# Log and exp table loaded ahead of the output loop, and the first unit's expert picks decoded and gathered in two halves of eight

## The chip, the cores and the metric

The kernel runs on one core of a Trainium2 chip. A core has a matrix engine (PE), a vector engine (DVE), a scalar engine (ACT), a general engine (POOL, which here only issues DMAs), a sync engine (SP, which also only issues DMAs) and 16 DMA engines that all queues share. Each engine works through its own list of instructions in order, and the engines wait for each other at semaphores. The metric is device time in microseconds (us) for one execution; less is better.

## The reference, cut to what matters

The model is a trunk of two layers on 256 tokens with 1024 features. Each layer has a mixer half (two kinds of attention, gates, an output projection) and a PEER half. The change lies where the mixer half ends and in the PEER half:

```python
x = x + gate1 * (merged @ w_out[l])
h2 = rms_norm(x, norm2_g[l]) * (1.0 + scale2) + shift2
x = x + gate2 * peer_ffn(h2, ...)

def peer_ffn(h, w_q, sub_keys, u, v):          # u, v: 16384 x 1024 each, per layer
    q = (h @ w_q).reshape(B, S, 8, 2, 128)
    sk = einsum('bshpd,hpnd->bshpn', q, sub_keys)       # 128 scores, twice per head
    top_s, top_i = lax.top_k(sk, 16)
    cand_s = top_s[..., 0, :, None] + top_s[..., 1, None, :]      # 256 sums
    cand_i = top_i[..., 0, :, None] * 128 + top_i[..., 1, None, :]
    best_s, best_pos = lax.top_k(cand_s.reshape(..., 256), 16)
    expert_idx = take_along_axis(cand_i, best_pos)
    gates = softmax(best_s)
    act = gelu(einsum('tkd,td->tk', take(u, expert_idx), h))      # 128 experts per token
    return einsum('tk,tkd->td', gates * act, take(v, expert_idx))
```

Every token reads 128 rows of u and of v in each layer: 256 tokens x 128 experts x 8 KB, which is 268 MB per layer.

## The kernel before, in words

**Mixer half.** Weights come in chunks of 512 KB. SP loads a chunk into one of four raw buffers as soon as the chunk that was in it has been split. ACT makes the rounded high part (L420), DVE the low part (L427), and PE multiplies (L448). The output projection is a loop over 8 chunks, written out on each engine: PE multiplies, DVE adds the result to x, ACT squares it (L795), and PE sums the squares over the features. `root` on ACT (L802) then takes the inverse root of the mean square as exp(-0.5 ln(.)); ahead of it stands a load of the activation table with ln and exp (L805). DVE scales x, ACT and DVE make the two parts of the new source h2.

**Query chunks and scores.** 16 chunks (M_WQ + 0 to M_WQ + 15, here query chunk 0 to 15) give the queries of 8 heads. After each second chunk PE multiplies with the sub-keys (L697), ACT stores the scores. The splits run three chunks ahead of the products.

**Picks on DVE.** A unit is one head for one block of 128 tokens, so there are 16 units with 16 picks each. For a unit DVE finds the best 16 of 128 scores twice (`subkey_topk`), forms 256 sums and finds their best 16 (`pair_topk`), and turns the positions into expert numbers (`topk_record`). The hardware finds eight maxima at a time: `top16` is MAX, MAX_INDEX, MATCH_REPLACE, MAX, MAX_INDEX. `topk_record` splits each position into row and column, compares them with 0 to 15 (512 elements), multiplies by the keys, sums up, and so gets both key numbers; three small instructions make the expert number. The whole chain of unit 0 stands in DVE's list between the split of query chunk 4 and that of query chunk 5, by the table `TOPK_WQ`. `d.link` marks an instruction and waits for it before the next; `d.mark` only marks it.

**Gathers.** POOL issues one indirect DMA for each pick of a unit (128 rows of 8 KB, 1.05 MB, L1425), 256 per layer, in order. It waits for `index_done` at each 16th pick, and before each gather for its buffer: 14 buffers, of which 8 are free from the start. Picks 8 to 11 take the buffers of picks 0 to 3 once PE has used them, which stands in PE's list behind query chunk 11 (`PICKS_WQ`). Picks 12, 13, 18, 19 take weight buffers that the last query chunks free, and picks 20 and 21 wait for `h2tok_done`, which PE signals after its last work of this stage (L680). From then on a buffer comes free whenever PE has added a pick (L707). DVE takes the dot product of each landed row with h2 (L1220), ACT applies gelu and makes a diagonal matrix of the weight (L895), and PE adds the weighted row (L707).

Of the kernel before, what the change touches and what calls it, by code (L numbers as in the profile page):

```python
# [35 lines left out]
U32 = mybir.dt.uint32  # L36
ACT = mybir.ActivationFunctionType
ALU = mybir.AluOpType
AX = mybir.AxisListType

P = 128
# [61 lines left out]
UNITS = 16  # L103
PICKS = 16
# [108 lines left out]
def build(nc, depth, consts, stream, ada, ada_pairs, subkeys, params, xT, cB, pos, final_g, pairs, outT):  # L213
    with ExitStack() as ctx:
# [92 lines left out]
        def col(base, n=1):  # L307
            return big[:, base:base + n]
# [43 lines left out]
        def top(base, n):  # L352
            return col(B_TK + base, n)
# [433 lines left out]
        def _(act):  # L787
# [13 lines left out]

            def root(norm):  # L802

                if norm % 2 == 0 or norm == 1:
                    act.preload_act_table_set("natural_log_exp_and_others")  # L805
                act.wait_ge(ssq_done, norm)
                inverse_root(0 if norm % 2 == 0 or norm == 1 else P, T).then_inc(rms_done, 1)
# [94 lines left out]
            for L in range(depth):  # L902
# [58 lines left out]
                for k in range(KD):  # L961
                    if k < KD - 1:
                        act.wait_ge(hs_read, nth(L, 2 * (KD - 1), KD - 1 + k + 1))
                    else:
                        chunk_used(act, L, M_BR + N_BR - 1)
                    act.wait_ge(pg_free, nth(L, N_BR + N_OUT, 2 + k + 1))
                    nc_act.activation(hs[:, 0, k * T:(k + 1) * T], col(B_MG + k * T, T),
                                      ACT.Copy).then_inc(src_hi, 1)
                for c in range(N_OUT):
                    act_high(act, L, M_OUT + c + AHEAD)  # L970
                    if c:
                        out_square(L, c - 1)
# [59 lines left out]
        def _(dve):  # L1032
# [104 lines left out]
            def pair_out(L, p):  # L1137
                dve.wait_ge(av_done, nth(L, PAIRS, p + 1))
                v.tensor_copy(col(B_Y + p * T, T), yac[:, 2 + p % 2, 0:T]).then_inc(y_taken, 1)

            def top16(values, cut, best, index):

                d.link(v.max(best[:, 0:8], values))
                d.mark(v.max_index(index[:, 0:8], best[:, 0:8], values))
                d.link(v.match_replace(cut, best[:, 0:8], values, LOWEST))
                d.link(v.max(best[:, 8:16], cut))
                d.link(v.max_index(index[:, 8:16], best[:, 8:16], cut))

            def scores_in(L, h):

# [4 lines left out]
                top16(col(B_SKV + 256 * i + p * P, P), top(K_CUT, P), top(K_VAL + 16 * p, 16),  # L1155
                      top(K_REC + 16 * p, 16).bitcast(U32))

            def pair_topk(i):

                cand = top(K_CAND, 256)  # L1160
                shape = [P, 16, 16]
                d.link(v.tensor_tensor(cand.rearrange("p (a b) -> p a b", a=16),
                                       top(K_VAL, 16).unsqueeze(2).to_broadcast(shape),
                                       top(K_VAL + 16, 16).unsqueeze(1).to_broadcast(shape), ALU.add))
                pos_ = top(K_POS, 16).bitcast(U32)
                top16(cand, top(K_CCUT, 256), top(K_BEST8, 16), pos_)

            def topk_record(L, i):

                pos_ = top(K_POS, 16).bitcast(U32)  # L1170
                rec = top(K_RECS, 64)
                d.mark(v.tensor_copy(top(K_BEST + 16 * i, 16), top(K_BEST8, 16)))
                d.mark(v.tensor_scalar(top(K_REC + 32, 16).bitcast(U32), pos_, 4, None, ALU.logical_shift_right))
                d.link(v.tensor_scalar(top(K_REC + 48, 16).bitcast(U32), pos_, 15, None, ALU.bitwise_and))
                d.mark(v.tensor_copy(rec, top(K_REC, 64).bitcast(U32)))
                v.tensor_scalar(col(Q_NEG + i), top(K_BEST8, 1), -1.0, None, ALU.mult).then_inc(topk_done, 1)
                d.join()
                eq = top(K_CAND, 512).rearrange("p (c r a) -> p c r a", c=2, a=16)
                places = rec[:, 32:64].rearrange("p (c r) -> p c r", c=2)
                keys = rec[:, 0:32].rearrange("p (c a) -> p c a", c=2)  # L1180
                shape = [P, 2, 16, 16]
# [3 lines left out]
                d.link(v.tensor_reduce(top(K_PRES, 32).rearrange("p (c r) -> p c r", c=2), eq, AX.X, ALU.add))  # L1185
                d.link(v.tensor_scalar(top(K_PRES, 16), top(K_PRES, 16), 128.0, float(L * EXPERTS), ALU.mult, ALU.add))
                d.link(v.tensor_tensor(top(K_PRES, 16), top(K_PRES, 16), top(K_PRES + 16, 16), ALU.add))
                v.tensor_copy(col(Q_IDX + 16 * i, 16).bitcast(U32), top(K_PRES, 16)).then_inc(index_done, 1)

            def topk_part(L, i, part):  # L1190

                if part < 2:
                    subkey_topk(i, part)
                elif part == 2:
                    pair_topk(i)
                else:
                    topk_record(L, i)
# [197 lines left out]
        @block.gpsimd  # L1395
        def _(pool):
            g = nc.gpsimd
            for L in range(depth):
                def load_ada(a):

                    n = L * N_ADA + a
                    if n >= SA:
                        pool.wait_ge(ada_free, n - SA + AP)
                    pool.dma_start(adab(a % SA, AP * CH), ada_pairs[n // AP, :, :]).then_inc(  # L1404
                        ada_in[a // AP % AB], 16)

                if L == 0:

                    pool.wait_ge(first_ada_in[KD - 1], 32)
                for a in range(0, ada_columns(L), AP):  # L1410
                    load_ada(a)

                def gather(n):

                    r = SLOT_OF[n]
                    before = USES[r].index(n) - 1
                    if before >= 0:
                        pool.wait_ge(slot_done, L * SLOTS + USES[r][before] + 1)
                    elif RING_BIG <= r < RING_BIG + W:

                        pool.wait_ge(chunk_done, (L + 1) * SPLITS + r - RING_BIG + 1)
                    elif r >= RING_BIG + W:

                        pool.wait_ge(h2tok_done, L * TT + TT)
                    g.indirect_dma_start(row(L, n), None, pairs,  # L1425
                                         bass.IndirectOffsetOnAxis(ap=col(Q_IDX + n).bitcast(U32), axis=0)).then_inc(
                        row_in[SLOT_OF[n]], 16)

                for n in range(SLOTS):
                    if n % PICKS == 0:  # L1430
                        pool.wait_ge(index_done, L * UNITS + n // PICKS + 1)
                    gather(n)


# [71 lines left out]
```

## Time and profile before

| what | value |
|---|---|
| median of 3 runs | 1798.13 us (1798.08 to 1798.93) |
| the profiled execution | 1795.46 us, its span 1793.7 us |
| mean granted TensorE clock | 0.949 of full speed |
| busy | PE 1479.3 us (82%), DVE 1331.2 us (74%), ACT 576.5 us (32%), POOL 513.5 us (29%) |
| HBM read | 661.01 MB |
| chain that ended last | DMA 44%, PE 38%, DVE 12% |

The span is from the first to the last instruction; 1.76 us of the profiled execution lie around it. The chain that ended last is followed back from the last instruction: at each step to what released it, or to the instruction before it on its engine. PE is busy most of the time, but a busy PE is not a full one, and in the long gather phases it waits for rows. Layer 0 takes the first 910 us, layer 1 the rest; in each the gather phase is the last 650 us.

### The profile page before, as it was taken

The page shows a single profiled execution, that of the slowest core. Times are in us where ns is not written, and L with a number is a line of the kernel's source. Part 1 is how long each engine was busy: PE and PEld are TensorE (multiplying, and loading weights), DVE is VectorE, ACT ScalarE, POOL GpSimd, SP SyncE. Part 2 cuts the span into 40 slices and gives each one's busy share as a digit, 9 for nine tenths or more (in the row PEclk, how much of TensorE's full clock was granted, in tenths as well). Part 3 has the DMA queues.
Part 4 walks back from the last instruction along what each step waited for, and adds up shares of the span by engine and source line. Part 5 has one row for each costly group of instructions (what it writes and reads, how often), then busy time and mean ns, then how long its engine had stood idle before and what let it go on. Part 6 is the DMA issues. An engine that isn't in the chain of part 4 may idle for free.

```text
span 1793.7 us, 17889 instructions
## 1 busy us (share of the span) xinstructions
PE 1479.3 (82%) x6040; PEld 883.9 (49%) x6040; DVE 1331.2 (74%) x3073; ACT 576.5 (32%) x1285; POOL 513.5 (29%) x556
## 2 busy tenths in 40 slices
PE   2999899878778787777799998997788878778787
PEld 2999896323333233333378998853333323333333
DVE  7898897876777777675579886986777676777554
ACT  3565542222222212221246655331222222221222
POOL 0000024433434333333200000343433433333330
PEclk8999999998999999999999999999988999898989
DMA  9877869999999999999967763999999999999995
GB/s 382 272 263 259 297 268 421 421 421 421 422 421 422 421 421 422 421 420 421 422 232 257 251 202 110 391 419 421 421 421 421 421 422 421 421 421 422 422 421 232
DMA packets 102619, 663.24 MB, mean 370 GB/s; under 512 B 11776, under 2 KB 11904, under 8 KB 31488
## 3 DMA queue, kind: packets, MB, share of 16 engines
q0 software_dynamic: 79488, 578.85, 78.6%
q1 hardware_dynamic: 23040, 83.26, 13.2%
q8 instruction: 48, 0.79, 0.2%
q14 instruction: 43, 0.35, 0.1%
HBM read 661.01 MB, written 1.05 MB: 369 GB/s over the span
## 4 chain that ended last, share of the span: by engine, by line
DMA 44%; PE 38%; DVE 12%; ACT 2%; issue 2%; SPq 1%; POOL 0%; DVEq 0%; ACTq 0%
DMA late<-pairs,big 24%; DMA big<-pairs,big 19%; PE yac L707 16%; PE acc L448 10%; PE pg L448 5%; DVE late L1220 2%; DVE big L1220 1%; PE acc L574 1%; PE acc L601 1%; DVE wsp L427 1%; DVE big L1078 1%; ACT big L895 1%; DMA big<-ada 1%; PE yac L670 1%; PE yac L697 1%
## 5 line engine op out<-in xcount | busy, mean ns | idle before, releaser
L707 PE MATMUL yac<-big 128*128 128x512 f32 x1216 | 601.2, 643 | 180.4 <-ACT big L895 180.4
L707 PEld LDWEIGHTS yac<-big 128*128 128x128 f32 x1216 | 239.9, 203 | 520.2 <-issue 271.0
L707 PE MATMUL yac<-late,big 128*128 128x512 f32 x832 | 402.7, 626 | 69.6 <-ACT big L895 69.6
L1425 POOL DMA_INDIRECT big<-pairs,big x304 | 294.3, 968 | 576.5 <-PE yac L707 464.2
L707 PEld LDWEIGHTS yac<-late,big 128*128 128x128 f32 x832 | 165.1, 202 | 298.1 <-issue 198.3
L1425 POOL DMA_INDIRECT late<-pairs,big x208 | 197.6, 950 | 293.7 <-PE yac L707 265.9
L448 PE MATMUL acc<-hs,wsp 128*128 128x256 f32 x2016 | 258.2, 286 | 4.4 <-DVE wsp L427 4.4
L1220 DVE CUSTOM_DVE_ANT_0 big<-big,acc 128x1024 f32<-128x1024 f32 x148 | 179.9, 1220 | 110.0 <-DMA big<-pairs,big 109.1
L886 ACT ACTIVATE big<-big 128x4 f32<-128x4 f32 (+1 forms) x138 | 28.3, 205 | 707.9 <-DVE big L1220 707.9
L448 PEld LDWEIGHTS acc<-hs,wsp 128*128 128x128 f32 x2016 | 245.7, 191 | 11.5 <-issue 10.7
L1220 DVE CUSTOM_DVE_ANT_0 big<-big,pg 128x1024 f32<-128x1024 f32 x156 | 187.8, 1219 | 81.8 <-DMA big<-pairs,big 80.5
L895 ACT ACTIVATE big<-con,big 128x128 f32<-128x128 f32 x512 | 164.7, 390 | 231.4 <-DVE big L1235 224.8
L1220 DVE CUSTOM_DVE_ANT_0 late<-late,acc 128x1024 f32<-128x1024 f32 x108 | 131.2, 1220 | 88.0 <-DMA late<-pairs,big 87.5
L427 DVE TENSOR_TENSOR wsp<-raw,wsp 128x1024 fp32r<-128x1024 f32 x132 | 160.5, 1221 | 23.5 <-ACT wsp L420 22.8
L420 ACT ACTIVATE wsp<-raw 128x1024 fp32r<-128x1024 f32 x132 | 138.6, 1055 | 118.6 <-PE acc L448 58.6
L1220 DVE CUSTOM_DVE_ANT_0 late<-late,pg 128x1024 f32<-128x1024 f32 x100 | 120.8, 1219 | 60.9 <-DMA late<-pairs,big 60.5
L1404 POOL DMA_DIRECT2D big<-ada_pairs x40 | 21.4, 537 | 369.6 <-DVE big L1078 337.2
L1078 DVE CUSTOM_DVE_ANT_0 big<-big 128x1024 f32<-128x1024 f32 x96 | 116.3, 1219 | 10.5 <-DMA big<-ada_pairs 6.1
L448 PE MATMUL pg<-hs,wsp 128*128 128x256 f32 x768 | 96.4, 286 | 5.8 <-DVE hs L1072 5.8
L448 PEld LDWEIGHTS pg<-hs,wsp 128*128 128x128 f32 x768 | 93.6, 192 | 7.0 <-issue 6.5
L824 ACT ACTIVATE big<-acc 128x256 f32<-128x256 f32 x92 | 34.3, 373 | 76.6 <-PE acc L448 64.6
L574 PE MATMUL acc<-hs,wsp 128*128 128x256 f32 x128 | 23.2, 357 | 24.5 <-ACT hs L813 24.5
(137 smaller groups left out, 1093.0 us busy)
## 6 DMA issues: line engine op xcount, KB each, us to landing
raw<-stream SPq DMA_DIRECT2D x132, 512.0 KB
big<-ada_pairs POOLq DMA_DIRECT2D x40, 1024.0 KB, 7.2
big<-ada SPq DMA_DIRECT2D x16, 512.0 KB, 13.4
big<-pairs,big POOLq DMA_INDIRECT x304, 21.3
late<-pairs,big POOLq DMA_INDIRECT x208
big<-subkeys SPq DMA_DIRECT2D x2, 1024.0 KB, 13.0
x<-xT SPq DMA_DIRECT2D x1, 1024.0 KB, 10.0
con<-consts SPq DMA_DIRECT2D x1, 706.0 KB, 4.4
```

The costliest lines, as they stand in the source:

```text
L420: nc.scalar.activation(split(L, m, 0, 0, CH), raw[:, nth(L, SPLITS, m) % RAW, :], ACT.Copy).then_inc(hi_done, 1)
L427: nc.vector.tensor_tensor(split(L, m, 1, 0, CH), raw[:, nth(L, SPLITS, m) % RAW, :], split(L, m, 0, 0, CH).bitcast(F32), ALU.subtract).the ...
L448: mm = pe.matmul(out, split(L, m, a, k * P, (k + 1) * P), hs[:, b, k * T:(k + 1) * T], start=(k == k0 and n == 0), stop=(k == k1 - 1 and n ...
L574: pe.matmul(outs[c], split(L, m + c, a, k * P, (k + 1) * P), hs[:, 0, k * T:(k + 1) * T], start=(k == 0 and n == 0), stop=False)
L707: mm = pe.matmul(yac[:, 2 * t + w, :], diag(n), row(L, n)[:, D + w * 512:D + (w + 1) * 512], start=(n % (SLOTS // TT) == 0), stop=(n % (SL ...
L824: nc_act.activation(dst, acc[:, e % 2, 0:T], ACT.Copy).then_inc(acc_free, 1)
L886: nc_act.activation(col(Q_ACT + n, end - n), col(Q_DOT + n, end - n), ACT.Gelu).then_inc(gelu_done, 1)
L895: nc_act.activation(diag(n), ident, ACT.Copy, scale=col(Q_ACT + n)).then_inc(diag_done, 1)
L1078: return v.tensor_tensor_reduce(w, w, cact, 1.0, 0.0, ALU.mult, ALU.add, out)
L1220: ins = v.tensor_tensor_reduce(row(L, n)[:, 0:D], row(L, n)[:, 0:D], h2, 1.0, 0.0, ALU.mult, ALU.add, col(Q_DOT + n))
L1404: pool.dma_start(adab(a % SA, AP * CH), ada_pairs[n // AP, :, :]).then_inc(ada_in[a // AP % AB], 16)
L1425: g.indirect_dma_start(row(L, n), None, pairs, bass.IndirectOffsetOnAxis(ap=col(Q_IDX + n).bitcast(U32), axis=0)).then_inc(row_in[SLOT_OF[ ...
```

## The change

`root` no longer loads the ln and exp table for the second norm of a layer; ACT loads it after it has made the high part of the output projection's source, ahead of that projection's loop. For unit 0, DVE finds the best eight sums, decodes these eight positions and signals `index_done`, and only then takes the other eight out, decodes them and signals again. POOL waits for the first signal at pick 0 and for the second at pick 8; `index_done` now counts 17 per layer. The decode makes the expert number with one instruction in the place of three; the layer's offset is added to the keys instead, which is one more instruction in layer 1. The copy of the best scores and the negated maximum (`topk_done`) stand behind the decode.

```diff
             def root(norm):
-                if norm % 2 == 0 or norm == 1:
+                if norm == 1:
                     act.preload_act_table_set("natural_log_exp_and_others")
...
                                       ACT.Copy).then_inc(src_hi, 1)
+                act.preload_act_table_set("natural_log_exp_and_others")
                 for c in range(N_OUT):
                     act_high(act, L, M_OUT + c + AHEAD)
...
+            def top8(values, best, index):
+                d.link(v.max(best, values))
+                return v.max_index(index, best, values)
...
+            def decode(L, i, r0, r1, scratch, keys_too):
+                n = r1 - r0
+                pos_ = top(K_POS + r0, n).bitcast(U32)
+                d.mark(v.tensor_scalar(top(K_REC + 32 + r0, n).bitcast(U32), pos_, 4, None, ALU.logical_shift_right))
+                d.link(v.tensor_scalar(top(K_REC + 48 + r0, n).bitcast(U32), pos_, 15, None, ALU.bitwise_and))
+                if keys_too:
+                    d.link(v.tensor_copy(top(K_RECS, 64), top(K_REC, 64).bitcast(U32)))
+                    if L:
+                        base = top(K_RECS + 16, 16)
+                        d.link(v.tensor_scalar(base, base, float(L * EXPERTS), None, ALU.add))
+                else:
+                    d.link(v.tensor_copy(top(K_RECS + 32, 32), top(K_REC + 32, 32).bitcast(U32)))
...
-                d.link(v.tensor_scalar(top(K_PRES, 16), top(K_PRES, 16), 128.0, float(L * EXPERTS), ALU.mult, ALU.add))
-                d.link(v.tensor_tensor(top(K_PRES, 16), top(K_PRES, 16), top(K_PRES + 16, 16), ALU.add))
-                v.tensor_copy(col(Q_IDX + 16 * i, 16).bitcast(U32), top(K_PRES, 16)).then_inc(index_done, 1)
+                d.link(v.tensor_reduce(top(K_PRES, 2 * n).rearrange("p (c r) -> p c r", c=2), eq, AX.X, ALU.add))
+                v.scalar_tensor_tensor(col(Q_IDX + 16 * i + r0, n).bitcast(U32), top(K_PRES, n), 128.0,
+                                       top(K_PRES + n, n), ALU.mult, ALU.add).then_inc(index_done, 1)
...
+            def first_unit(L):
+                pos_ = top(K_POS, 16).bitcast(U32)
+                cand, best = pair_sums(), top(K_BEST8, 16)
+                d.link(top8(cand, best[:, 0:8], pos_[:, 0:8]))
+                decode(L, 0, 0, 8, K_CCUT, True)
+                d.join()
+                d.link(v.match_replace(top(K_CCUT, 256), best[:, 0:8], cand, LOWEST))
+                d.link(top8(top(K_CCUT, 256), best[:, 8:16], pos_[:, 8:16]))
+                decode(L, 0, 8, 16, K_CAND, False)
+                best_kept(0)
...
                 for n in range(SLOTS):
-                    if n % PICKS == 0:
-                        pool.wait_ge(index_done, L * UNITS + n // PICKS + 1)
+                    if n == 0:
+                        pool.wait_ge(index_done, L * (UNITS + 1) + 1)
+                    elif n == 8 or n % PICKS == 0:
+                        pool.wait_ge(index_done, L * (UNITS + 1) + n // PICKS + 2)
                     gather(n)
```

DVE's list in layer 0 from the positions of unit 0 to the split of query chunk 5, before (L1175 copies keys and positions, L1182 to L1185 are the 512-element decode, L1188 is what POOL waits for):

```order
L1172 COPY big<-big 128x16 [waits dve_step]
L1173 TENSOR_SCALAR big<-big 128x16
L1174 TENSOR_SCALAR big<-big 128x16
L1175 CAST big<-big 128x64 [waits dve_step]
L1176 TENSOR_SCALAR big<-big 128x1
L1182 TENSOR_TENSOR big<-big,con 128x512 [waits dve_step]
L1184 TENSOR_TENSOR big<-big 128x512 [waits dve_step]
L1185 TENSOR_REDUCE big<-big 128x32 [waits dve_step]
L1186 TENSOR_SCALAR big<-big 128x16 [waits dve_step]
L1187 TENSOR_TENSOR big<-big 128x16 [waits dve_step]
L1188 CAST big<-big 128x16 [waits dve_step]
L427 TENSOR_TENSOR wsp<-raw,wsp 128x1024 [waits hi_done] x3
```

The same place on DVE after the change, from the first MAX_INDEX on the sums to the second one (L1197 is what POOL waits for):

```order
L1145 MAX_INDEX big<-big 128x8 [waits dve_step]
L1180 TENSOR_SCALAR big<-big 128x8 [waits dve_step]
L1181 TENSOR_SCALAR big<-big 128x8
L1183 CAST big<-big 128x64 [waits dve_step]
L1193 TENSOR_TENSOR big<-big,con 128x256 [waits dve_step]
L1195 TENSOR_TENSOR big<-big 128x256 [waits dve_step]
L1196 TENSOR_REDUCE big<-big 128x16 [waits dve_step]
L1197 SCALAR_TENSOR_TENSOR big<-big 128x8 [waits dve_step]
L1218 MATCH_REPLACE big<-big 128x256 [waits dve_step]
L1144 MAX big<-big 128x8 [waits dve_step]
L1145 MAX_INDEX big<-big 128x8 [waits dve_step]
```

Behind these rows a second decode of the same length follows, then the copy, the negation and the three splits. The MATCH_REPLACE, MAX and MAX_INDEX of the second eight have moved from before the first signal to behind it.

ACT's list in layer 0 at the end of the output loop, before: the table load stands between the last square and the logarithm (L799), which waits for PE's sum.

```order
L420 ACTIVATE wsp<-raw 128x1024 [waits chunk_done,landed0]
L795 ACTIVATE big<-x 128x256 [waits pg_free] x2
L805 ACT_TABLE_LOAD
L799 ACTIVATE big<-yac,con 128x256 [waits ssq_done]
L800 ACTIVATE big<-big 128x256 [waits act_step]
```

ACT's list after the change, at the head of the output loop, where the load now stands; between L795 and L799 there is none any more.

```order
L967 ACTIVATE hs<-big 128x256 [waits pg_free,hs_read] x7
L967 ACTIVATE hs<-big 128x256 [waits pg_free,chunk_done]
L969 ACT_TABLE_LOAD
L420 ACTIVATE wsp<-raw 128x1024 [waits chunk_done,landed1]
L420 ACTIVATE wsp<-raw 128x1024 [waits chunk_done,landed2]
```

The load has moved by the eight high parts and eight squares of the loop.

## Rows read from the trace of the kernel before

**Rows 1.** The page: the chain that ended last, by engine.

```profile
DMA 44%; PE 38%; DVE 12%; ACT 2%; issue 2%; SPq 1%; POOL 0%; DVEq 0%; ACTq 0%
```

**Rows 2.** Busy time by stretch (start:end, length; last three: clock, DMA share, GB/s).

```profile
core 0: us, PE busy (x) PEld busy (x) DVE busy (x) ACT busy (x) POOL busy (x), PEclk, DMA share, GB/s
255.00:900.00 645.00, 514.28 (x1318) 234.24 (x1317) 456.79 (x1144) 154.04 (x404) 237.97 (x251) 0.95 1.01 421
240.00:304.00 64.00, 60.33 (x425) 52.12 (x424) 53.85 (x147) 24.27 (x47) 23.44 (x21) 1.00 0.94 383
1120.00:1180.00 60.00, 58.35 (x408) 50.33 (x408) 50.45 (x137) 22.56 (x42) 22.37 (x20) 1.00 0.97 392
```

**Rows 3.** Timeline of POOL, gathers 0, 8, 20 of each layer (start, length, idle before).

```profile
243.16 1.71 POOL L1425 DMA_INDIRECT big<-pairs,big  x1 [10.23 <-DVE big L1188]
...
272.77 0.94 POOL L1425 DMA_INDIRECT big<-pairs,big  x1 [17.16 <-PE yac L707]
...
303.26 0.94 POOL L1425 DMA_INDIRECT late<-pairs,big  x1 [4.27 <-PE acc L680]
...
1120.15 1.71 POOL L1425 DMA_INDIRECT big<-pairs,big  x1 [83.96 <-DVE big L1188]
...
1149.75 0.94 POOL L1425 DMA_INDIRECT big<-pairs,big  x1 [17.14 <-PE yac L707]
...
1180.25 0.94 POOL L1425 DMA_INDIRECT late<-pairs,big  x1 [4.27 <-PE acc L680]
```

**Rows 4.** Busy time by stretch as in Rows 2, short stretches where transfers thin out.

```profile
1150.00:1152.00 2.00, 2.00 (x6) 0.87 (x5) 1.75 (x4) 0.00 (x0) 1.22 (x2) 1.00 0.97 328
...
1182.00:1184.00 2.00, 2.00 (x6) 0.93 (x5) 2.00 (x5) 0.00 (x0) 1.15 (x2) 1.00 0.94 373
...
902.00:904.00 2.00, 2.00 (x6) 0.94 (x5) 0.93 (x4) 0.60 (x2) 0.00 (x0) 1.00 0.07 29
```

**Rows 5.** Timeline of ACT and PE around the root of layer 0.

```profile
220.01 1.28 ACT L805 ACT_TABLE_LOAD   x1
221.30 0.47 ACT L799 ACTIVATE big<-yac,con 128x256 f32<-128x256 f32 x1
...
220.04 0.70 PE L527 MATMUL yac<-big,con 128*128 128x256 f32 x2 [0.30 <-ACT big L795]
223.43 5.40 PE L574 MATMUL acc<-hs,wsp 128*128 128x256 f32 x32 [2.69 <-ACT hs L813]
```

**Rows 6.** Timeline of ACT early in the output loop of layer 0.

```profile
196.72 1.06 ACT L420 ACTIVATE wsp<-raw 128x1024 fp32r<-128x1024 f32 x1 [2.23 <-PE pg L448]
```

**Rows 7.** Timeline of DVE, unit 0 of layer 0, from the sums on.

```profile
236.69 0.43 DVE L1162 TENSOR_TENSOR big<-big 128x256 f32<-128x256 f32 x1
237.15 0.43 DVE L1143 MAX8 big<-big 128x8 f32<-128x256 f32 x1
...
239.00 0.09 DVE L1147 MATCH_VALUE_LOAD big<-big 128x8 f32 x1
...
239.53 0.17 DVE L1172 COPY big<-big 128x16 f32<-128x16 f32 x1
...
239.89 0.20 DVE L1175 CAST big<-big 128x64 f32<-128x64 uint32 x1
...
240.12 0.69 DVE L1182 TENSOR_TENSOR big<-big,con 128x512 f32<-128x512 f32 x1
...
242.50 0.17 DVE L1187 TENSOR_TENSOR big<-big 128x16 f32<-128x16 f32 x1
242.71 0.17 DVE L1188 CAST big<-big 128x16 uint32<-128x16 f32 x1
242.79 3.49 DVE L427 TENSOR_TENSOR wsp<-raw,wsp 128x1024 fp32r<-128x1024 f32 x3
```

**Rows 8.** Timeline of PE, query chunks 5 and 6 of layer 0.

```profile
244.16 5.99 PE L448 MATMUL acc<-hs,wsp 128*128 128x256 f32 x48 [2.19 <-DVE wsp L427]
```

**Rows 9.** Busy time by stretch as in Rows 2, behind the root of layer 0.

```profile
224.00:226.00 2.00, 2.00 (x11) 2.00 (x11) 2.00 (x6) 2.00 (x7) 0.00 (x0) 0.50 0.17 70
```

More of the change, by code:

```diff
@@ L1139, in pair_out @@
                 v.tensor_copy(col(B_Y + p * T, T), yac[:, 2 + p % 2, 0:T]).then_inc(y_taken, 1)
+            def top8(values, best, index):
+                d.link(v.max(best, values))
+                return v.max_index(index, best, values)
             def top16(values, cut, best, index):
-                d.link(v.max(best[:, 0:8], values))
-                d.mark(v.max_index(index[:, 0:8], best[:, 0:8], values))
+                d.mark(top8(values, best[:, 0:8], index[:, 0:8]))
                 d.link(v.match_replace(cut, best[:, 0:8], values, LOWEST))
-                d.link(v.max(best[:, 8:16], cut))
-                d.link(v.max_index(index[:, 8:16], best[:, 8:16], cut))
+                d.link(top8(cut, best[:, 8:16], index[:, 8:16]))
             def scores_in(L, h):
@@ L1156, in subkey_topk, with pair_sums @@
                       top(K_REC + 16 * p, 16).bitcast(U32))
-            def pair_topk(i):
+            def pair_sums():
                 cand = top(K_CAND, 256)
@@ L1164, in pair_topk @@
                                        top(K_VAL + 16, 16).unsqueeze(1).to_broadcast(shape), ALU.add))
+                return cand
+            def pair_topk(i):
                 pos_ = top(K_POS, 16).bitcast(U32)
[L1166 to L1181, printed above, removed]
@@ new lines, in pair_topk @@
+                top16(pair_sums(), top(K_CCUT, 256), top(K_BEST8, 16), pos_)
+            def decode(L, i, r0, r1, scratch, keys_too):
[10 more added lines that the diff above has]
+                    d.link(v.tensor_copy(top(K_RECS + 32, 32), top(K_REC + 32, 32).bitcast(U32)))
+                eq = top(scratch, 32 * n).rearrange("p (c r a) -> p c r a", c=2, a=16)
+                places = top(K_RECS + 32, 32).rearrange("p (c r) -> p c r", c=2)[:, :, r0:r1]
+                keys = top(K_RECS, 32).rearrange("p (c a) -> p c a", c=2)
+                shape = [P, 2, n, 16]
@@ L1184, in topk_record, with best_kept @@
                 d.link(v.tensor_tensor(eq, eq, keys.unsqueeze(2).to_broadcast(shape), ALU.mult))
-                d.link(v.tensor_reduce(top(K_PRES, 32).rearrange("p (c r) -> p c r", c=2), eq, AX.X, ALU.add))
-                d.link(v.tensor_scalar(top(K_PRES, 16), top(K_PRES, 16), 128.0, float(L * EXPERTS), ALU.mult, ALU.add))
-                d.link(v.tensor_tensor(top(K_PRES, 16), top(K_PRES, 16), top(K_PRES + 16, 16), ALU.add))
-                v.tensor_copy(col(Q_IDX + 16 * i, 16).bitcast(U32), top(K_PRES, 16)).then_inc(index_done, 1)
+                d.link(v.tensor_reduce(top(K_PRES, 2 * n).rearrange("p (c r) -> p c r", c=2), eq, AX.X, ALU.add))
+                v.scalar_tensor_tensor(col(Q_IDX + 16 * i + r0, n).bitcast(U32), top(K_PRES, n), 128.0,
+                                       top(K_PRES + n, n), ALU.mult, ALU.add).then_inc(index_done, 1)
+            def best_kept(i):
+                d.mark(v.tensor_copy(top(K_BEST + 16 * i, 16), top(K_BEST8, 16)))
+                v.tensor_scalar(col(Q_NEG + i), top(K_BEST8, 1), -1.0, None, ALU.mult).then_inc(topk_done, 1)
+                d.join()
+            def topk_record(L, i):
+                decode(L, i, 0, 16, K_CAND, True)
+                best_kept(i)
+            def first_unit(L):
[3 more added lines that the diff above has]
+                decode(L, 0, 0, 8, K_CCUT, True)
+                d.join()
+                d.link(v.match_replace(top(K_CCUT, 256), best[:, 0:8], cand, LOWEST))
+                d.link(top8(top(K_CCUT, 256), best[:, 8:16], pos_[:, 8:16]))
+                decode(L, 0, 8, 16, K_CAND, False)
+                best_kept(0)
             def topk_part(L, i, part):
@@ L1193, in topk_part @@
                     subkey_topk(i, part)
+                elif i == 0:
+                    if part == 2:
+                        first_unit(L)
                 elif part == 2:
```

## The prediction, made before the changed kernel was timed

> **What bounds the kernel now.** I read the page's chain first: DMA has 44% of it and PE 38% [rows 1]. Then the busy time by stretch. From 255 to 900 us the 16 DMA engines are busy without a gap (share 1.01) and move 421 GB/s [rows 2]; the gather phase of layer 1 looks the same once it has begun. A gather is 1.05 MB, so 256 of them take 256 x 2.49 = 637 us per layer, and nothing that PE, DVE or ACT do inside that phase moves its end as long as the DMA engines always have a gather to work on. So the end of a layer is the time at which the DMA engines become busy for good, plus a fixed amount of bytes. This change touches only the ramp: when the first gathers start, and whether the engines run dry after them.
>
> The ramp has three gates, read from POOL's timeline. Gather 0 waits for DVE's expert numbers (243.16 us in layer 0, 1120.15 in layer 1). Gathers 1 to 7 follow at once. Gather 8 waits until PE has used pick 0 (272.77, 1149.75), and gather 20 until PE has done its last work of the stage (303.26, 1180.25) [rows 3]. Between gates 0 and 20 PE has nearly no pause: 60.33 of 64 us busy, and 2.19 of the missing 3.67 us are one stall [rows 2, 8]. So gates 8 and 20 stand in a PE-bound stretch, and only gate 0 belongs to DVE.
>
> **How much backlog the DMA engines have at gates 8 and 20.** From 240 to 304 us they moved 64 x 383 = 24.5 MB [rows 2]. Up to gather 19 there are 20 gathers (20.97 MB) and, by the code, 9 weight chunks of 0.52 MB (seven of the query chunks, two of the next layer), 25.7 MB. So 1.2 MB are left at 304 us, 2.8 us of work, and the engines would run dry at 306.8. Gather 20 is issued at 303.26 and a gather's data begin some 2.8 us after its issue (my estimate: the one issued at 1180.25 ends the thin stretch of 1182 to 1184), so at 306.1: 0.7 us to spare. For gather 8 the same sum (12.55 MB moved up to 275.6, of 8.39 + 4.72 = 13.1) leaves 1.35 us to spare. In layer 1 there are two weight chunks less. By 1180 us 60 x 392 = 23.5 MB of 24.6 MB are moved, the engines run dry at 1182.7, and gather 20's data come at 1183.05: nothing to spare. The rows show it: 373 GB/s in 1182 to 1184, and 328 GB/s at 1150 to 1152, behind gather 8 [rows 4]. So in layer 1 the mean DMA engine already waits at both PE gates.
>
> **The change part by part.**
> **Table load.** It takes 1.28 us from 220.01, and the logarithm starts at 221.30. PE's sum, which it also waits for, ends at 220.74 [rows 5]. Without the load it starts at about 220.74: gain 0.56 us on everything behind it, in each layer. In its new place ACT waits 2.23 us for PE before its next high part [rows 6], which hides 1.28 us; without that cover it would cost 1.28 us and make this part a loss of 0.7.
> The Trainium skill, page "ScalarE: Activation LUTs", section "What ACT_TABLE_LOAD costs", gives about 2.66 us for a switch, load and drain together. By that the logarithm could not have started before 222.6, and the gain would be 1.9 us. The trace does not agree: 1.28 us and the next instruction right behind it [rows 5]; the measurement decides.
>
> **First signal of unit 0.** Before, from the sums at 236.69 to the end of L1188 at 242.88 [rows 7]. Now, start to start: sums 0.46, MAX 0.47, MAX_INDEX 0.53, the shift and the mask 0.28, the copy of 64 0.24, three 256-element instructions at 0.46 each (a 256-element one has 0.43 in the row, a 512-element one 0.69) 1.38, and the last small one 0.17: 3.53 us instead of 6.19. Gain 2.66 us; in layer 1 one small instruction more (0.21, as between 242.50 and 242.71), gain 2.45. With the table load, gather 0 starts 3.22 us earlier in layer 0 and 3.01 in layer 1.
>
> **The whole of unit 0 on DVE.** Before 6.10 us from the sums to the splits at 242.79. Now the 3.45 us above, less overlap, are followed by MATCH_REPLACE 0.50, MAX 0.47, MAX_INDEX 0.53, shift and mask 0.28, copy 0.22, 1.38, and copy and negation 0.30: 7.1 us. So the splits start 1.0 us later, in layer 1 1.2 us. Queued behind them on DVE are the splits of query chunks 5, 6 and 7, and PE stands still for the first of them: it waited 2.19 us for exactly this instruction [rows 8]. It has no other slack, so the extra time goes straight into PE's path. Net of the table load, PE's gates 8 and 20 come **0.46 us later in layer 0 and 0.67 us later in layer 1**. The shorter decode of the other units saves 0.28 us each in layer 0 and 0.07 in layer 1, on a DVE that waits for rows there: nothing.
>
> **Sum.** Layer 1 first: its mean DMA engine waits at gates 8 and 20 already, so starting gather 0 earlier only makes it dry earlier, and the gate is 0.67 us later: **+0.7 us**. If instead its engines never ran dry, the layer would gain 3.0. I take the first, since the dips in rows 4 show the waiting. Layer 0: the mean engine has 0.7 us to spare at gate 20, the gate comes 0.46 later, so it can win 0.2 us of the 3.2. But the phase ends with the last of the 16 engines, not with the mean one: at 902 to 904 us the share is 0.07, one engine of sixteen still working alone [rows 4]. An engine that is late at gate 20 has more backlog and runs dry less. The ends are 0.2 and 3.2 us; no row tells which engine is late at the gate, so I take the middle, **1.6 us of gain**. Together 0.7 - 1.6 = -0.9 us: the profiled execution would go from 1795.46 to 1794.6. It lay 2.67 us under the median of the runs; with the same distance the median is **1797.2 us**.
>
> **The rivals.**
> **A, the start decides.** If the last engine is never dry in either layer, the whole 3.2 + 3.0 us stay: 1791.9. For it speaks the lone late engine at 902 us; against it that all engines thin out at gate 8 of layer 1.
> **B, PE's clock falls in the longer stall.** The granted clock was 0.50 in 224 to 226 us (1.2 GHz), after PE had waited 2.69 us for the root [rows 5, 9]; after 2.19 us at 244 it stayed at 1.00. The change makes the second stall about 3.2 us. If the clock falls there as after the root, a stretch like the one at half speed costs up to 1.7 us (27 matmuls at 0.125 us more). PE's gates then come 2.2 us later in layer 0, of which 0.7 are spare, and 2.4 in layer 1: 1.5 + 2.4 = +3.9, so 1802.0, slower by 0.22%. It decides from the point at which the stall is as long as the root's.
> The Trainium skill, page "TensorE: Matmul & The Clock Gate", section "What's actually happening", says that the clock is halved by how idle PE has been of late and that this does not start with the program; by it both this rival and the next can happen in one run and not in another.
> **C, the clock no longer falls behind the root.** The wait of 2.69 us shrinks to 2.13, less than the stall that left the clock up. Then the 32 matmuls take 4.0 us instead of 5.40 (48 took 5.99 at full clock [rows 8]), so 1.4 us per layer for all three gates: 1797.2 - 2.8 = 1794.4.
> **D, the gathers crowd out the weights.** Started earlier, they share the DMA engines with query chunks 9 to 11 from the first moment. The same bytes are moved, so PE waits at most about 1 us per layer: 1799.2.
>
> **How the numbers follow.** A measurement of this kernel tells about 0.2%, 3.6 us, from no change: faster is below 1794.5, slower above 1801.7. Chances: the forecast 0.60 (its own range 1795.5 to 1799.0), A 0.10, B 0.06, C 0.10, D 0.10, anything else 0.04. Faster comes from A and a part of C, 0.13; slower from B and what is left, 0.06; within 0.2% 0.81. The range leaves out most of A and the end of B: 1793.5 to 1800.5.
>
> **What would show it.** Gather 0 should be issued at about 240 us and its like 880 us later, but gathers 8 and 20 at 273.2 and 303.7, later than before, with PE's stall at query chunk 5 at 3.2 us in the place of 2.19 and the one before it at 2.1 in the place of 2.69. Between gathers 7 and 8 of layer 0 a dip under 400 GB/s should appear that was not there, and layer 1's should be wider. Wrong would be: gates 8 and 20 earlier than before, a clock at 0.5 behind query chunk 5, or a gather phase that ends 3 us earlier in each layer.

## The result, and the profile after

The changed kernel takes 1802.83 us (median of 16 runs, 1798.60 to 1805.90), the kernel before 1798.79 us on the same chips (16 runs, 1796.11 to 1804.01). The ratio is 1.0018, 95% interval 1.0011 to 1.0026: **slower by 0.18%**, 3.2 us by the ratio and 4.0 by the medians. 1797.2 us were forecast, with a range up to 1800.5, so the time is outside it. The profiled execution took 1803.44 us (span 1801.4).

The clearest reading is PE's timeline at query chunk 5 of both layers (start, length; in brackets the idle time before and its releaser). They answer [rows 8], and the last row is the last set of additions of layer 0.

```profile
223.18 5.67 PE L574 MATMUL acc<-hs,wsp 128*128 128x256 f32 x32 [2.17 <-ACT hs L813]
...
245.39 8.37 PE L448 MATMUL acc<-hs,wsp 128*128 128x256 f32 x48 [3.40 <-DVE wsp L427]
...
1126.14 8.33 PE L448 MATMUL acc<-hs,wsp 128*128 128x256 f32 x48 [3.62 <-DVE wsp L427]
...
899.06 12.26 PE L707 MATMUL yac<-big 128*128 128x512 f32 x24 [2.82 <-ACT big L895]
```

In layer 0 the same 48 matmuls took 5.99 us before, behind a stall of 2.19 us; the timeline of the kernel before has the same in layer 1:

```profile
1121.15 5.98 PE L448 MATMUL acc<-hs,wsp 128*128 128x256 f32 x48 [2.19 <-DVE wsp L427]
```

The stall is 1.21 us longer in layer 0 (1.43 in layer 1), and the work behind it 2.4 us longer in both. The busy time by stretch of the changed kernel gives the reason: behind the stall the granted clock is 0.50, which is 1.2 of 2.4 GHz. In the same view the third and fourth row show the DMA engines going dry ahead of gather 8 (last three columns: clock, DMA share, GB/s).

```profile
core 0: us, PE busy (x) PEld busy (x) DVE busy (x) ACT busy (x) POOL busy (x), PEclk, DMA share, GB/s
246.00:248.00 2.00, 2.00 (x11) 2.00 (x11) 1.97 (x5) 0.00 (x0) 1.70 (x2) 0.50 0.98 397
1128.00:1130.00 2.00, 2.00 (x11) 2.00 (x11) 1.86 (x10) 0.00 (x0) 1.70 (x2) 0.50 0.94 340
274.00:276.00 2.00, 2.00 (x9) 1.04 (x8) 1.97 (x3) 0.65 (x2) 0.00 (x0) 1.00 0.05 20
1156.00:1158.00 2.00, 2.00 (x6) 0.81 (x5) 2.00 (x4) 0.00 (x0) 0.40 (x1) 1.00 0.00 0
240.00:304.00 64.00, 60.12 (x405) 52.09 (x404) 53.69 (x149) 21.05 (x41) 23.01 (x20) 0.95 0.92 365
1120.00:1180.00 60.00, 56.38 (x374) 48.56 (x373) 54.46 (x152) 19.84 (x39) 20.70 (x19) 0.94 0.85 341
```

POOL's timeline has gathers 0, 8 and 20 of layer 0, and then of layer 1; they answer [rows 3].

```profile
240.49 0.98 POOL L1461 DMA_INDIRECT big<-pairs,big  x1 [7.81 <-DVE big L1197]
...
276.89 0.94 POOL L1461 DMA_INDIRECT big<-pairs,big  x1 [24.01 <-PE yac L707]
...
306.88 0.94 POOL L1461 DMA_INDIRECT late<-pairs,big  x1 [4.27 <-PE acc L680]
...
1121.24 0.98 POOL L1461 DMA_INDIRECT big<-pairs,big  x1 [81.42 <-DVE big L1197]
...
1157.60 0.94 POOL L1461 DMA_INDIRECT big<-pairs,big  x1 [23.97 <-PE yac L707]
...
1187.59 0.94 POOL L1461 DMA_INDIRECT late<-pairs,big  x1 [4.27 <-PE acc L680]
```

In layer 0 gather 0 goes out 2.67 us earlier than before, gather 8 4.12 later and gather 20 3.62 later. Layer 1 is best read from its own start, the 32 matmuls of L574 (914.53 us before, 918.00 after): gather 0 is 2.38 us earlier, gather 8 4.38 later, gather 20 3.87 later, and the rest of the span is 4.2 us longer (1801.4 - 918.0 against 1793.7 - 914.53). The other edits did what they say. In ACT's timeline the table load has gone into the output loop, and the logarithm waits for PE's sum alone; in DVE's timeline the first half of unit 0 ends with L1197 and the splits begin at 244.02, where they began at 242.79 [rows 5, 7].

```profile
193.83 1.28 ACT L969 ACT_TABLE_LOAD   x1
...
221.05 0.47 ACT L799 ACTIVATE big<-yac,con 128x256 f32<-128x256 f32 x1 [0.79 <-PE yac L527]
```

```profile
236.71 0.43 DVE L1166 TENSOR_TENSOR big<-big 128x256 f32<-128x256 f32 x1
...
240.04 0.17 DVE L1197 SCALAR_TENSOR_TENSOR big<-big 128x8 uint32<-128x8 f32 x1
...
244.02 3.50 DVE L427 TENSOR_TENSOR wsp<-raw,wsp 128x1024 fp32r<-128x1024 f32 x3
```

### The profile page after: what moved, and what is told of

Its sections match the earlier page's. It is cut to its first block, busy times and chain, and to the rows that moved or that the text cites. A ratio compares the mean times of both kernels' runs of the same rounds, so it can differ in the third digit from the quotient of the medians.

```text
span 1801.4 us, 17889 instructions
## 1 busy us (share of the span) xinstructions
PE 1491.4 (83%) x6040; PEld 890.1 (49%) x6040; DVE 1330.6 (74%) x3039; ACT 577.0 (32%) x1285; POOL 513.8 (29%) x556
## 4 chain that ended last, share of the span: by engine, by line
DMA 46%; PE 37%; DVE 12%; ACT 2%; issue 2%; SPq 1%; POOL 0%; DVEq 0%; ACTq 0%
DMA late<-pairs,big 24%; DMA big<-pairs,big 21%; PE yac L707 14%; PE acc L448 11%; PE pg L448 5%; DVE late L1256 2%; DVE big L1256 1%; PE acc L574 1%; PE acc L601 1%; DVE big L1079 1%; DVE wsp L427 1%; DVE big L1145 1%; ACT big L895 1%; DVE big L1144 1%; DMA big<-ada 1%
## 5 line engine op out<-in xcount | busy, mean ns | idle before, releaser
L448 PE MATMUL acc<-hs,wsp 128*128 128x256 f32 x2016 | 262.9, 289 | 7.0 <-DVE wsp L427 7.0
L448 PEld LDWEIGHTS acc<-hs,wsp 128*128 128x128 f32 x2016 | 250.4, 195 | 14.1 <-issue 13.3
L1144 DVE MAX8 big<-big 128x8 f32<-128x128 f32 (+1 forms) x192 | 64.9, 338 | 5.1 <-DVE big L1383 0.4
L1145 DVE FIND_INDEX8 big<-big 128x8 uint32<-128x128 f32 (+1 forms) x192 | 63.3, 330 | 0.0
```

Source lines behind the costliest of these rows:

```text
L448: mm = pe.matmul(out, split(L, m, a, k * P, (k + 1) * P), hs[:, b, k * T:(k + 1) * T], start=(k == k0 and n == 0), stop=(k == k1 - 1 and n ...
L1144: d.link(v.max(best, values))
L1145: return v.max_index(index, best, values)
```

## The experiments

Ratios are to the kernel before on the same chip, with their 95% intervals; the runs come from three chips, so kernels on different chips are best compared by their ratios. The time given for a kernel is its median; rows are from one profiled execution of it.

**One half of the change at a time.** First the table load alone moved:

```diff
-                if norm % 2 == 0 or norm == 1:
+                if norm == 1:
                     act.preload_act_table_set("natural_log_exp_and_others")
...
+                act.preload_act_table_set("natural_log_exp_and_others")
                 for c in range(N_OUT):
```

> The kernel before with the table load alone moved ahead of the output loop; the first unit as before. Theory 1 (the longer stall at query chunk 5 lets PE's clock fall, and this makes the change slow): the stall here keeps its 2.2 us, the root is 0.5 us shorter per layer, so about 1 us under the kernel before. Theory 2 (the early gathers crowd out the weights): the same, about -1 us. Neither theory expects this part to cost anything; if it is slower than before by 1 us or more, the table load is the cause.

1797.52 us, ratio 0.9996 (0.9987 to 1.0005). Then all the rest of the change, with the table load where it was:

> The changed kernel with the table load back at the root: only the split first unit and the shorter decode. Both theories expect all of the loss here, and 1 us more for the missing table gain: about +4 us against the kernel before, with 48 matmuls of query chunks 5 and 6 at 8.4 us instead of 6.0.

1803.09 us, ratio 1.0029 (1.0019 to 1.0040). The loss is in the divided unit 0. That the table load takes a little of it back is what the medians say; its own interval takes in no effect. (The profiled execution of the second kernel took 1810.34 us, far above its median.) PE's timeline of the first of the two had a surprise, the unchanged stall of 2.19 us with a fallen clock behind it, in both layers:

```profile
245.01 7.48 PE L448 MATMUL acc<-hs,wsp 128*128 128x256 f32 x48 [2.19 <-DVE wsp L427]
...
1122.15 7.48 PE L448 MATMUL acc<-hs,wsp 128*128 128x256 f32 x48 [2.19 <-DVE wsp L427]
```

**The second half behind the splits.** The changed kernel, but DVE takes the second eight of unit 0 (from MATCH_REPLACE on) behind the splits of query chunks 5 to 7:

```diff
-TOPK_WQ = ((1, 0, 0), (1, 0, 1), (1, 0, 2), (1, 0, 3), (4, 1, 0), ...
+TOPK_WQ = ((1, 0, 0), (1, 0, 1), (1, 0, 2), (4, 0, 3), (4, 1, 0), ...
...
                 decode(L, 0, 0, 8, K_CCUT, True)
                 d.join()
+
+            def second_half(L):
...
                     if part == 2:
                         first_unit(L)
+                    else:
+                        second_half(L)
```

> The changed kernel, but the second eight picks of unit 0 are taken out and decoded behind the splits of query chunks 5, 6 and 7 instead of ahead of them. Gather 0 still starts as early as in the changed kernel. Theory 1: PE's stall at query chunk 5 nearly goes, the clock stays at 2.4 GHz, gathers 8 and 20 are issued about 6 us earlier than in the changed kernel and 2.5 us earlier than before: 3 to 6 us under the kernel before. Theory 2: the gathers are as early and crowd the weights as much, so the time stays at +2 to +4 us.

**1793.44 us, ratio 0.9974 (0.9965 to 0.9983)**: faster than both kernels. Gather 0 is as early as in the changed kernel (240.54 us), PE has no stall, and gathers 8 and 20 come at 271.55 and 301.54 us. PE's and POOL's timelines:

```profile
240.83 1.05 PE L697 MATMUL yac<-big 128*128 128x128 f32 x8
241.64 6.00 PE L448 MATMUL acc<-hs,wsp 128*128 128x256 f32 x48
```

```profile
271.55 1.52 POOL L1468 DMA_INDIRECT big<-pairs,big  x1 [18.64 <-PE yac L707]
...
301.54 0.94 POOL L1468 DMA_INDIRECT late<-pairs,big  x1 [4.27 <-PE acc L680]
```

**The clock alone.** The changed kernel with 24 matmuls in PE's stall whose results nobody reads:

```diff
+                    if c == 4:
+                        for f in range(FILL):
+                            pe.matmul(pg[:, f % 2, 0:T], hs[:, 0, 0:P], hs[:, 0, 0:T],
+                                      start=True, stop=True)
```

> The changed kernel with 24 matmuls on PE (128x256, about 3.0 us) in the stall ahead of query chunk 5; their result is overwritten. They end before the split that PE waits for, so the stall keeps its length and only its idleness goes. Theory 1: the clock stays up, the 48 matmuls behind take 6.0 instead of 8.4 us, gathers 8 and 20 come 2.4 us earlier than in the changed kernel, and the time falls by 3 to 4 us of it, to about that of the kernel before (+-1 us). Theory 2: no change against the changed kernel, about +3 us.

1800.08 us, ratio 1.0010 (1.0001 to 1.0019). PE reaches chunk 5 no sooner (245.88 us against 245.39), but does it at full clock, in both layers:

```profile
242.23 3.11 PE L770 MATMUL pg<-hs 128*128 128x256 f32 x24
245.88 5.99 PE L449 MATMUL acc<-hs,wsp 128*128 128x256 f32 x48 [0.53 <-DVE wsp L428]
```

Against the changed kernel the useless work saves 2.8 us by the medians and 1.4 by the ratios, which take out the difference between the chips; the two intervals overlap, so the times alone don't prove it. The rows do show the clock's part: 5.99 us in the place of 8.37. Even so the kernel stays slower than before. The rest fits the longer stall, which the filler doesn't shorten; this run alone doesn't show it.

**The same filler before.** 14 such matmuls in the stall of the kernel before:

> The kernel before with 14 extra products on the tensor engine (operands and a bank that nobody else uses then, results thrown away) in its stall of 2.19 us ahead of chunk 5, about 1.8 us of work that fits in the stall. It asks whether the kernel before too pays for the clock there in part of its runs, as the run with the table alone moved did (48 matmuls in 7.48 us instead of 5.99). Theory: it does in some, so 0.3 to 1.5 us under the kernel before, 1796.8 to 1798.0, the 48 matmuls in 5.99 us in both layers. Rival (the fall is an accident of that one profile, the median of the kernel before has none of it): the same as before within 0.3 us. If the extra products overrun the stall: slower by up to 0.5 us.

1797.98 us, ratio 0.9995 (0.9986 to 1.0004), 5.99 us behind the stall in both layers. The median is 0.56 us lower, as the theory had it, but the interval takes in no effect: unclear.

**The stall alone.** The kernel before with unit 0 made longer, and nothing earlier:

```diff
                 v.tensor_copy(col(Q_IDX + 16 * i, 16).bitcast(U32), top(K_PRES, 16)).then_inc(index_done, 1)
+                if i == 0:
+                    for _ in range(2):
+                        d.link(v.tensor_tensor(eq, eq, eq, ALU.mult))
```

> The kernel before with two extra vector passes over 128x512 (0.69 us each, 1.4 us in all) behind the index of unit 0: the stall ahead of chunk 5 becomes as long as in the changed kernel (2.19 + 1.4 = 3.6 us) while gather 0 starts when it did before; the decode is otherwise as before. Theory S: slower than before by 1.3 us (0.95 x 1.4) in each layer, and by up to 2.7 us of clock in both together: 1801 to 1805, with the 48 matmuls behind the stall in 7.5 us or more. Rival (the split decode itself, not the stall's length, costs the time): within 1 us of before, 1798 to 1799.5.

1804.22 us, ratio 1.0035 (1.0022 to 1.0049). A longer stall with the old decode costs at least about what the change costs; whether it costs more, the two intervals (five runs here) don't say. PE's timeline has the clock fallen behind one of the two stalls of the same length:

```profile
246.25 8.25 PE L448 MATMUL acc<-hs,wsp 128*128 128x256 f32 x48 [3.64 <-DVE wsp L427]
...
1127.00 5.98 PE L448 MATMUL acc<-hs,wsp 128*128 128x256 f32 x48 [3.63 <-DVE wsp L427]
```

**What the early start is worth.** First in the changed kernel, gather 0 held for the second signal:

```diff
                     if n == 0:
-                        pool.wait_ge(index_done, L * (UNITS + 1) + 1)
+                        pool.wait_ge(index_done, L * (UNITS + 1) + 2)
```

> The changed kernel with one edit: GpSimd waits for the second signal of unit 0 before gather 0 as well, so that all 16 gathers of unit 0 start together, some 3.5 us later than in the changed kernel and about when they did before; the vector engine's and the tensor engine's work is the same. Theory S (the stall decides): the time follows how long the tensor engine stalls at chunk 5 and at what clock it comes out of it, and an earlier gather 0 is worth almost nothing, 0.1 us of time for each us of start or less, since gathers 8 and 20 wait for rows to be used up. From the first four runs: a table of start (3.5 us earlier in each layer) and stall (1.2 longer with the filler, 2.2 shorter with the later second half) fits with 0.1 per us of start and about 0.95 per us of stall. So this kernel within 1 us of the changed one, 1802.5 to 1804. Rival A (the start decides after all, and the change's loss is larger than the stall shows): slower than the changed kernel by most of 7 us, 1807 or above. Rival D (the early gathers crowd out the weight transfers, and that is what lengthened the stall): back toward the kernel before, 1800 or under, with a shorter stall than 3.4 us at chunk 5.

1802.23 us, ratio 1.0027 (1.0016 to 1.0037), the same as the changed kernel within the intervals: 0.6 us less by the medians, 1.6 more by the ratios. The rows show where the start went. With gather 0 at 243.65 us in layer 0, 3.2 us later, the DMA engines stay busy in the stretch from 274 us in which they moved 20 GB/s in the changed kernel.

```profile
243.65 1.93 POOL L1461 DMA_INDIRECT big<-pairs,big  x1 [11.11 <-DVE big L1197]
...
273.98 0.94 POOL L1461 DMA_INDIRECT big<-pairs,big  x1 [17.66 <-PE yac L707]
```

```profile
274.00:276.00 2.00, 2.00 (x6) 0.84 (x5) 0.31 (x1) 0.00 (x0) 1.70 (x2) 1.00 1.01 416
1152.00:1160.00 8.00, 8.00 (x34) 4.82 (x33) 7.11 (x12) 3.74 (x9) 2.13 (x3) 1.00 0.63 228
```

Layer 0 owes this in part to the clock, which stayed up behind a stall of 3.17 us in this execution (48 matmuls in 5.98 us), so that gather 8 came 2.9 us earlier too. Layer 1 is the fairer comparison, since the clock fell in both (8.49 us here): gather 0 is 2.75 us later (1123.99 us), gather 8 comes at 1156.82 in the place of 1157.60, and from 1152 to 1160 us the DMA share is 0.63, where the changed kernel has 0.27:

```profile
1152.00:1160.00 8.00, 8.00 (x39) 5.22 (x38) 7.76 (x23) 3.09 (x7) 1.87 (x2) 1.00 0.27 81
```

That is 2.9 us less of standing still, about what the start was held. Most of the early start became a longer dry stretch ahead of gather 8.

Then in the kernel without the stall, gather 0 held until the split of chunk 7:

```diff
                         pool.wait_ge(index_done, L * (UNITS + 1) + 1)
+                        chunk_split(pool, L, M_WQ + 7)
```

> The kernel with the second half of unit 0 put behind the splits of chunks 5 to 7 (1793.44 us), with one edit: gather 0 waits until the split of chunk 7 is done, 3.4 us later in each layer than there; no stall at chunk 5 either way. It measures what 3.4 us of start are worth when nothing stalls. Theory S: 0.1 us of time per us of start, so 0 to 1.2 us above that kernel, 1793.4 to 1794.7. Rival A (the start decides): 4 to 6.8 us above it, 1797.5 to 1800.

1796.21 us, ratio 0.9983 (0.9974 to 0.9992), between the two theories: 2.8 us above the version that starts early by the medians, 1.6 by the ratios, for a start 3.8 us later in layer 0 and 3.9 in layer 1, counted from PE's query chunk 5 (3.4 us from the start of the span in layer 0). The profiles don't show those 1.6 us in one place: the last additions of layer 0 begin 0.60 us later than in that version (895.82 us against 895.22), those of layer 1, counted from the start of the layer, not later at all, and the 24 additions at the end of layer 0 took 13.58 us against 12.18 by the clock that they got. So by the medians an early start is worth some 0.4 us per us, and by the profiles less; how much of it is real stays open.

**The other parts in the best version.** With five products of the ones matrix (ten matmuls in the trace) in PE's wait for the second root:

```diff
+                for f in range(5):
+                    pe.matmul(pg[:, f % 2, 0:T], ones, con[:, 0:T], start=True, stop=True)
                 first_two(L, M_WQ, E_WQ, 3)
```

> The kernel with the second half of unit 0 behind the splits of chunks 5 to 7 (1793.44 us), with five products of the ones matrix (0.38 us each, 1.9 us in all, results thrown away) on the tensor engine in its wait of 2.17 us for the second root of each layer. The 32 matmuls that follow took 5.12 us in layer 0, where the clock stayed at 1.00, and 5.64 us in layer 1, where it fell to 0.50; in other runs 5.7 to 5.9. Theory (the clock falls in that wait in part of the runs, and its price lies on the path): 0.3 to 1.5 us under that kernel, 1792.0 to 1793.1, with the granted clock at 1.00 behind both roots. Rival (these matmuls wait for their source anyway, so the clock there costs nothing): within 0.3 us of it. If the extra products overrun the wait: slower by up to 0.7 us.

1792.56 us, ratio 0.9970 (0.9959 to 0.9981), the fastest of all, though the intervals don't part it from the version without the products. The clock stays at 1.00 behind both roots, and the 32 matmuls take 5.13 and 5.12 us. PE's timeline:

```profile
219.99 2.32 PE L762 MATMUL pg<-con 128*128 128x256 f32 x10
222.32 5.13 PE L574 MATMUL acc<-hs,wsp 128*128 128x256 f32 x32
```

And with the table load back in the wait for the root:

> The kernel with the second half of unit 0 behind the splits of chunks 5 to 7 (1793.44 us), with the table load put back where it stood in the kernel before, in the wait for the second root. What the moved table is worth there: the wait grows from 2.17 to 2.69 us in each layer, so 1.0 us slower by the theory that each us of the tensor engine is a us of time, 1794.5 (and up to 2.5 us slower where the clock falls more often in the longer wait). Rival (the gain is in the order of unit 0 alone): within 0.3 us of that kernel.

1795.86 us, ratio 0.9984 (0.9974 to 0.9993): 2.4 us slower than the version without this edit by the medians, 1.8 by the ratios, with intervals that overlap a little. The other two pairs point the same way (the changed kernel against the one with the load put back, the load alone against before), so moving the load very likely gains; whether it is more than the 1.0 us of the two shorter waits the intervals don't say.

## Why the prediction was wrong

**The sizes that held.** The table load: 0.56 us forecast, 0.52 measured (wait for the root 2.17 in the place of 2.69). Gather 0 at about 240 us: 240.49. Gathers 8 and 20 later than before, the dip ahead of gather 8: there. Unit 0 on DVE was forecast 1.0 us longer and is 1.2 (7.31 us against 6.10). In layer 0 the table load's gain was gone before the stall: the clock fell behind the shorter wait for the root too (32 matmuls in 5.67 us against 5.40), so the stall began level with before (241.99 against 241.97 us).

**The step that failed** is the chance of rival B, 0.06. Its mechanism and its place are what was measured. That its time (1802.0 us) is so near is partly luck: the stall and the clock's price were larger than it had them, and the two profiled executions differ by 8.0 us where it had 3.9. The prediction gave the point from which it decides, a stall as long as the root's 2.69 us, and forecast a stall of 3.2 us itself: by its own row the condition was met. The one row named against it is the stall of 2.19 us in layer 0, which had left the clock up. The same trace had a row that spoke for it: at the start of layer 1 the clock fell to 0.50 after a wait of 2.01 us, behind a stretch of small matmuls with waits between them, and 32 matmuls took 6.10 us, where 5.12 are seen at a clock of 1.00.

```profile
914.53 6.10 PE L574 MATMUL acc<-hs,wsp 128*128 128x256 f32 x32 [2.01 <-ACT hs L813]
```

The profiles of all kernels give a count that one execution can't:

```
PE's wait ahead of chunk 5    kernels (both layers of each)                clock fell
3.17 to 3.64 us               after, split only, start held, longer unit   6 of 8
2.19 us                       before, table only                           2 of 4
0.74 us or none               the six with a filler or a later half        0 of 12
```

A fall cost 1.4 to 2.5 us behind the long stalls (2.3 or more in five of the six) and 1.5 behind the short ones, where 1.7 had been the bound. The working of that bound doesn't come out as printed (27 matmuls at 0.125 us more are 3.4 us), and no row of before gives the 27. The traces also show that the length of the stall alone doesn't decide: 8.25 and 5.98 us behind two stalls of 3.64 and 3.63 us of one execution. The Trainium skill, page "TensorE: Matmul & The Clock Gate", section "What's actually happening", says that the monitor which sets the clock runs free of the kernel's start, so that the same kernel has its change of clock after another number of matmuls from run to run. The page says this of the rise at a kernel's start; these traces agree for the fall inside a kernel.

**The term that was mis-sized** is the delay of gathers 8 and 20: +0.46 and +0.67 us forecast, +3.62 and +3.87 measured at gather 20. In layer 0 that is 1.2 us of stall and 2.4 of clock; gather 8 has 0.5 more, since it follows the first additions by 2.66 us in the place of 2.16. The kernel with the start held has the same 2.66, so it isn't the early start. In layer 0 all kernels in which POOL waits for the second signal at pick 8 have 2.66 us or more, and all others 2.15 or 2.16. Gather 9, which has no such wait, comes 3.9 us behind the first additions both before and after the change; so the added wait is the likely cause, though no run takes it out alone.

**The reasoning of the sum** held for layer 1 and can't be settled for layer 0. Layer 1 was to follow its gates and nothing else: gather 20 is 3.87 us late, the layer 4.2. Layer 0 was to have room at the gate beyond the mean engine's 0.7 us. One way to test it is with two lines, one from gather 0 (+654.1 us, set by the kernel before) and one from gather 20 (+592.3, set by the changed kernel and the one with the longer unit); whichever is later should give the start of the last additions. The three kernels that set the lines fit by construction:

```
layer 0           gather 0   gather 20   the two lines    last additions
before            243.16     303.26      897.3   895.6    897.28
after             240.49     306.88      894.6   899.2    899.06
table only        244.01     305.61      898.1   897.9    898.00
split only        241.84     308.26      895.9   900.6    901.45
PE kept busy      240.98     304.98      895.1   897.3    897.62
start held        243.65     303.97      897.8   896.3    898.15
longer unit       243.80     307.62      897.9   899.9    900.09
second half later 240.54     301.54      894.6   893.8    895.22
later, held       243.94     301.04      898.0   893.3    895.82
```

All but the last agree within 0.9 us, and so do the three kernels that aren't in the list (within about 0.3). By these lines the start decided before, with 1.7 us to spare at the gate. By the same lines, had the gates come 0.46 us later and no more, the layer would have gained 1.3 us (897.3 - 303.72 - 592.3), where 1.6 were forecast. They came 3.62 later, the other line took over, and the last additions began 1.8 us later. But the last row lies 2.2 us under its line, and it is the one kernel that holds the start with no stall in the way; that the weights get the DMA engines while the gathers are held may be the reason, and wasn't tried. A plain sum, estimated from the same twelve profiles, does about as well (none off by more than 1.1 us): 0.26 us for each us of gather 0 and 0.77 for each us of gather 20. So the rows show that in layer 0 the late gate weighed more than the early start, and leave open whether either alone decides. The 1.6 us of gain, the middle of two ends, was a guess as much as a sum, and no run tests it at the gates that it assumed.

**The rivals.** A falls: holding the start changed nothing beyond the intervals in the changed kernel, and gathers that started early ended with a slower kernel. C had the clock stay up behind the shorter wait for the root. It fell in 11 of the 12 waits of 2.16 or 2.17 us in the six kernels that have them; and where it stayed up, at 1.00, the 32 matmuls took 5.12 us and not the 4.0 that C had, so its price was 0.3 us per layer and not 1.4. D falls as a mechanism: with the gathers held the stall was still 3.17 and 3.38 us, against 3.40 and 3.62, so at most 0.2 us of each comes from crowding. The profiled executions differ by 8 us, twice the medians, for a reason of their own: before was a low one (1795.46 us), and the last 24 additions of layer 0 took 10.57 us there and 12.26 after, at a clock of 0.50 for a part of them. That stall of 2.8 us ahead of them is in every kernel.

## What to carry to other kernels

Before work is put ahead of what an engine waits for, ask which of the queued instructions the waiting engine needs first: here the second half of a unit could stand behind three splits, and the change then gained 4.9 us by the medians where it had lost 4.0. The early start is worth 1.6 to 2.8 us of it; the rest lies with PE's stall, which is gone, and the table load. Where TensorE is on the path, price a stall with the clock that may fall behind it, and count the falls over several executions or layers, since one that stayed up proves little. A transfer that starts early gains little when a later gate lets the DMA engines run dry.

## What the runs showed of the hardware

A stall of 2.19 us was enough for the granted clock to fall in two of four cases, and ones of 3.17 and 3.63 us left it up; with the stall filled or gone it never fell (0 of 4 and 0 of 8). Ahead of the 32 matmuls of L574 waits of about 2 us did worse: these took clearly more than their 5.12 us at full clock behind 11 of 12 waits of 2.16 or 2.17 us and 9 of 12 of 2.01 us, and behind all 10 of 2.69 us. What a wait does to the clock depends on more than its length; on what, no run here shows. Useless matmuls in a stall gained time in the median of all three kernels that had them: 2.8, 0.56 and 0.88 us, none of them beyond the intervals alone.
